# Layer-0 modulation summed on VectorE from strips that GpSimd's queue loads

**Trace summary.** The page is one execution under the profiler, slowest core; times in us unless marked ns, Lnnn a source line. Parts: engine busy times, 40 slices in busy tenths (PEclk is TensorE's granted clock), DMA queues, the critical chain, the costliest instruction groups (busy, mean ns, idle before and its releaser), DMA issues.

```text
span 2020.4 us, 30004 instructions
## 1 busy us (share of the span) xinstructions
PE 1907.1 (94%) x11911; PEld 1638.2 (81%) x11911; DVE 1402.4 (69%) x1912; ACT 977.2 (48%) x1392; POOL 80.7 (4%) x173
## 2 busy tenths in 40 slices
PE   8999999989899999997999987999999999789998
PEld 7988787869488888876999873799989999648997
DVE  3873453636789889797787784587869876646755
ACT  4664401224477777774433545433454445464333
POOL 7000000000000000000000000000000000000000
PEclk9999999989899999997999988999999999899999
DMA  8543432116989999994888630499669957226653
GB/s 247 162 147 126 146 105 84 42 44 249 377 313 355 333 324 355 350 348 161 298 305 292 207 128 21 167 333 326 216 228 325 324 197 242 77 88 210 229 187 105
DMA packets 218567, 442.97 MB, mean 219 GB/s; under 512 B 12940, under 2 KB 163750, under 8 KB 201040
## 3 DMA queue, kind: packets, MB, share of 16 engines
q1 hardware_dynamic: 211888, 424.70, 60.9%
q0 software_dynamic: 6560, 16.63, 2.5%
HBM read 440.16 MB, written 1.14 MB: 218 GB/s over the span
## 4 chain that ended last, share of the span: by engine, by line
PE 66%; DVE 7%; ACT 5%; DMA 2%; issue 1%; SPq 0%; DVEq 0%; ACTq 0%
PE P L810 65%; ACT merged L1772 1%; DVE w_lo L2396 1%; DVE h L2349 1%; ACT w_hi L1806 1%; DVE xs L2349 1%; DMA ring<-in_w_up 1%; DMA ring<-in_ffn_w_up 1%; ACT sparse_slot L1772 1%; ACT proj L1772 1%; ACT st L1772 1%; DVE w_lo L2838 0%; PE P L1431 0%; DVE merged L2342 0%; DMA ring<-in_w_gate 0%
## 5 line engine op out<-in xcount | busy, mean ns | idle before, releaser
L810 PE MATMUL P<-x_parts,w_hi 128*128 128x256 f32 x2496 | 448.4, 282 | 2.7 <-DVE w_lo L2396 2.7
L2396 DVE TENSOR_TENSOR w_lo<-ring,w_hi 128x1024 fp32r<-128x1024 f32 x302 | 352.5, 1220 | 79.4 <-ACT w_hi L1806 78.8
L810 PEld LDWEIGHTS P<-x_parts,w_hi 128*128 128x128 f32 x2496 | 386.2, 188 | 14.2 <-issue 5.2
L810 PE MATMUL P<-w_hi,x_parts 128*128 128x256 f32 (+2 forms) x1504 | 372.6, 334 | 8.6 <-DVE w_lo L2838 4.4
L810 PE MATMUL P<-x_parts,w_lo 128*128 128x256 f32 x1248 | 350.4, 281 | 0.0
L1806 ACT ACTIVATE w_hi<-ring 128x1024 fp32r<-128x1024 f32 x302 | 299.3, 1051 | 99.6 <-DMA ring<-in_ffn_w_down 65.7
L2838 DVE TENSOR_TENSOR w_lo<-ring,w_hi 128x1024 fp32r<-128x1024 f32 x240 | 280.7, 1221 | 32.1 <-ACT w_hi L2045 29.5
L810 PEld LDWEIGHTS P<-w_hi,x_parts 128*128 128x128 f32 x1504 | 256.9, 190 | 43.9 <-issue 12.3
L2045 ACT ACTIVATE w_hi<-ring 128x1024 fp32r<-128x1024 f32 x240 | 240.7, 1052 | 90.1 <-DMA ring<-in_w_up 32.9
L810 PEld LDWEIGHTS P<-x_parts,w_lo 128*128 128x128 f32 x1248 | 235.1, 188 | 0.0
L810 PE MATMUL P<-w_lo,x_parts 128*128 128x256 f32 (+2 forms) x752 | 232.4, 331 | 0.0
(11 more groups left out here) (507 smaller groups left out, 2740.4 us busy)
## 6 DMA issues: line engine op xcount, KB each, us to landing
mod_w<-in_ada_w SPq DMA_DIRECT2D x52, 1024.0 KB, 10.9
ring<-in_ffn_w_up SPq DMA_DIRECT2D x44, 1024.0 KB, 9.9
ring<-in_ffn_w_down SPq DMA_DIRECT2D x44, 1024.0 KB, 5.2
ring<-in_w_in SPq DMA_DIRECT2D x40, 1024.0 KB, 5.8
ring<-in_w_gate SPq DMA_DIRECT2D x40, 1024.0 KB, 5.3
ring<-in_w_up SPq DMA_DIRECT2D x40, 1024.0 KB, 5.3
ring<-in_w_down SPq DMA_DIRECT2D x40, 1024.0 KB, 5.4
ring<-in_ffn_w_gate SPq DMA_DIRECT2D x40, 1024.0 KB, 5.6
```

The costliest lines, as they stand in the source:

```text
L810: return pe.matmul(o, l, r, start=start, stop=stop, **kw)
L2396: dve.tensor_tensor(w_lo[:, slot, c:c + half], ring[:, slot, c:c + half], w_hi[:, slot, c:c + half].bitcast(F32), ALU.subtract).then_inc(s ...
```

**Starting point.**

- median of 3 runs: 2012.97 us (2012.7 to 2013.3)
- profiled execution, own time: 2022.09 us
- span in the trace: 2020.4 us
- mean granted clock of TensorE: 0.97
- TensorE busy, products: 1907.1 us (94%)
- VectorE busy: 1402.4 us (69%)
- ScalarE busy: 977.2 us (48%)
- GpSimd busy: 80.7 us (4%)

**Computes.**

```python
x = first_block(x, ...)              # mixer, layer norm, experts, layer norm
cond = jax.nn.silu(c)                # 1 x 1024
for i in range(2):
    mod = cond @ ada_w[i] + ada_b[i] # 1024 x 9216: 9 chunks of 1024
    sh0, sc0, g0, sh1, sc1, g1, sh2, sc2, g2 = jnp.split(mod, 9, axis=-1)
    ...                              # ffn, attention (sparse, then differential), ffn
```

**Modification.** The 20 modulation units leave the ring. GpSimd's queue loads the same weights as 40 strips (128 rows x 1024 columns, 512 KB) into two buffers that are free during the mixer, each again once its strip is used. VectorE multiplies each strip by its column of `cond` and adds it to a row of sums; after eight strips four small products on TensorE add up the 128 partitions. The strips' steps are spread over the mixer. The tail's merge tiles now use eight regions of PSUM instead of two, and the gates of tiles 2 and 3 are multiplied early. In differential attention the rotation of the keys stands ahead of the wait for the lambda exponential on VectorE, ScalarE takes that exponential ahead of the last values, and TensorE takes the scores of the tile after next behind the transposes.

```diff
-STEPS += [("d_gate",), ("b_pre",)] + [("ada", n) for n in range(2)]
-STEPS += [_MERGE[8]] + [("ada", n) for n in range(2, EARLY_ADA)] + [_MERGE[9], ("d_attn",), _MERGE[10], ("d_intra",)]
+STEPS += [("d_gate",), ("b_pre",), _MERGE[8], _MERGE[9], ("d_attn",), _MERGE[10], ("d_intra",)]
...
+STRIPS_BEHIND = [(_MERGE[1], 1), (_MERGE[2], 3), (("c_out", 0), 1), (_MERGE[3], 1), (_MERGE[4], 2), (_MERGE[6], 1), (("c_out", 2), 2),
+                 (_MERGE[7], 2), (("c_out", 3), 2), (("b_pre",), 1), (_MERGE[9], 1)]
+STRIPS_BEHIND += [(("merge_part", 11 + c // 4, c % 4), 1) for c in range(16) if c != 7]
+STRIPS_BEHIND += [(("merge_part", 15, 1), 1), (_MERGE[16], 1), (_MERGE[17], 1), (STATE_PARTS[1], 1), (STATE_PARTS[3], 2), (STATE_PARTS[5], 1), (STATE_PARTS[8], 1)]
+STRIP_SUMS = _MERGE[5], _MERGE[8], ("merge_part", 12, 3), ("merge_part", 15, 0), STATE_PARTS[9]
...
+            def load_strip(k):
+                if k >= 2:
+                    pool.wait_ge(sem("strip_used"), k - 1)
+                load(strip_in[k % 2], strip_source(A, k), "strip_here%d" % (k % 2))
...
+            pool.wait_ge(sem("proj_out"), 2 * len(PROJ))
+            for k in range(STRIPS + 2):
+                if k < STRIPS:
+                    load_strip(k)
+                if k >= 9 and k % 8 == 1:
+                    store_strips(k // 8 - 1)
...
-            def split_merge(bank, d, g, w):
-
-                if d != 1:
-                    split_gate(bank, d, g)
+            def tail_merge(d):
+
+                if d >= 6:
+                    pe.wait_ge(sem("merged"), TAIL + d - 5)
                 if d == 0:
+                    pe.wait_ge(sem("merged"), TAIL - 1)
+                    for ahead in (0, 2):
+                        split_gate(ahead)
+                    pe.wait_ge(sem("ada_out"), ADA_CHUNKS)
+                    split_gate(3)
                     pe.wait_ge(sem("merged"), TAIL)
-                    split_gate(1 - bank, 1, g)
-                w = tail_weights(w, 512)
-                if d == 0:
+                    split_gate(1)
                     t.see("xm")
+                elif d >= 4:
+                    split_gate(d)
...
-            def p_ada(n):
...
+            def p_strip_sum(c):
+                pe.wait_ge(sem("strip_used"), 8 * c + 8)
+                if c:
+                    pe.wait_ge(sem("ada_out"), c)
+                for j in range(4):
+                    x = mm(P[32 * j:32 * j + 1, STRIP_BANKS[c], 0:256], ones[:, 0:1], strip_sum[:, 256 * j:256 * j + 256])
                 t.tell(x, "ada_used")
...
-                fill_ada(5)
...
-                fill_ada(3)
                 t.see("sorting")
...
-                        scores(n + 2)
-                    if n + 2 < len(units):
                         values(n + 2)
...
                     t.tell(x, "pt")
+                    if n + 2 < len(units):
+                        scores(n + 2)
...
-                values_out(0)
                 a.see("lam_in")
                 f(st[:, 56:58], st[:, 56:58], ACT.Exp, "lam_exp")
+                values_out(0)
...
+            def v_strip(k):
+                half, c, d = k % 2, k // 8, k % 8
+                if k == 0:
+                    v.see("cond")
+                if d == 0 and c:
+                    dve.wait_ge(sem("ada_used"), c)
+                dve.wait_ge(sem("strip_here%d" % half), (16 * 15 if half else 0) + 16 * (k // 2 + 1))
+                column = cols[:, V_C + d:V_C + d + 1]
+                if d == 0:
+                    ts(strip_sum, strip_in[half], column)
+                else:
+                    stt(strip_sum, strip_in[half], column, strip_sum, ALU.mult, ALU.add)
+                v.mark("strip_used")
...
+                for i in range(2):
+                    dve.wait_ge(sem("proj_out"), proj_before[0] + 15 + i)
+                    apply_rope(i, D + 512, 8)
+                    v.mark("roped")
                 v.see("lam_exp")
...
-                for i in range(2):
-                    dve.wait_ge(sem("proj_out"), proj_before[0] + 15 + i)
-                    apply_rope(i, D + 512, 8)
-                    v.mark("roped")
-                low(unit[0], (11,))
```

More of the change, by code:

```diff
@@ L47 @@
 ADA_CHUNKS = 5
[L48 to L56, removed]
+STRIPS = 8 * ADA_CHUNKS
+STRIP_BANKS = 7, 7, 7, 3, 5
 MOD_CHUNKS = {0: [(0, 5), (0, 6), (0, 7), (0, 8)], 2: [(1, 0), (1, 1), (1, 2), (1, 3)], 3: [(1, 4), (1, 5), (1, 6), (1, 7)], 5: [(1, 8)]}
@@ L138 @@
 _put(("b_uw",), [("tail_hi", 0), ("tail_hi", 1), ("tail_hi", 2)])
-_put(("b_o", 3), [("tail_lo", 0), ("tail_lo", 1)])
-STEPS += [("y_parts",), _MERGE[23], ("tail_lo", 2), _MERGE[24], ("tail_hi", 3), ("tail_lo", 3), _MERGE[25], ("tail_hi", 4),
-          ("out_parts", 0), ("tail_lo", 4), _MERGE[26], ("out_parts", 1), _MERGE[27], ("tail_hi", 5), ("out_parts", 2), ("tail_lo", 5), _MERGE[28],
+_put(("b_o", 3), [("tail_lo", 0), ("tail_lo", 1), ("tail_lo", 2)])
+STEPS += [("y_parts",), _MERGE[23], ("tail_hi", 3), ("tail_lo", 3), _MERGE[24], ("tail_hi", 4), _MERGE[25], ("tail_lo", 4),
+          ("out_parts", 0), _MERGE[26], ("out_parts", 1), ("tail_hi", 5), _MERGE[27], ("out_parts", 2), ("tail_lo", 5), _MERGE[28],
@@ new lines @@
+STRIPS_BEHIND += [(("merge_part", 11 + c // 4, c % 4), 1) for c in range(16) if c != 7]
+STRIPS_BEHIND += [(("merge_part", 15, 1), 1), (_MERGE[16], 1), (_MERGE[17], 1), (STATE_PARTS[1], 1), (STATE_PARTS[3], 2), (STATE_PARTS[5], 1), (STATE_PARTS[8], 1)]
+STRIP_SUMS = _MERGE[5], _MERGE[8], ("merge_part", 12, 3), ("merge_part", 15, 0), STATE_PARTS[9]
+_k = 0
+for _step, _count in STRIPS_BEHIND:
+    _put(_step, [("strip", k) for k in range(_k, _k + _count)])
+    _k += _count
+for c, _step in enumerate(STRIP_SUMS):
+    _put(_step, [("strip_sum", c)])
@@ L146, with merge_bank, strip_source @@
 TAIL = 24
 TAIL_PLACE = 1, 3, 2, 0, 1, 2, 3, 0, 2, 1
[L150 to L155, removed]
+TAIL_GATE_UNIT = 0, 2, 3, 5
+TAIL_BRANCH_UNIT = 1, 4
+TAIL_BANKS = 0, 1, 4, 5, 2, 3, 0, 1
+def merge_bank(k):
+    return TAIL_BANKS[k - TAIL] if k >= TAIL else k % 2
+def strip_source(A, k):
+    return A["ada_w_2"][0][k % 8 * 128:k % 8 * 128 + 128, k // 8 * D:k // 8 * D + D]
@@ L196, in weight_loads @@
     projections, out = out, []
[L197 to L201, removed]
+    proj_at, tail_at = [], []
     for step, *which in STEPS:
@@ L214, in weight_loads @@
                 tail_at += range(first, len(out))
-        elif step == "ada":
-            ada(which[0])
     tail_at += range(len(out), len(out) + 4)
     square(A["w_out"][0])
-    for n in range(EARLY_ADA, ADA_UNITS):
-        ada(n)
-    marks = {"moe": len(out), "ada": ada_at, "proj": proj_at, "tail": tail_at}
+    marks = {"moe": len(out), "proj": proj_at, "tail": tail_at}
     out += expert_units()
@@ L311, in build @@
     mod_raw = nc.dram_tensor("modulation_raw", (ADA_CHUNKS * D,), F32, kind="Internal").ap()
[L313 to L320, removed]
     def chunks_ahead(n):
@@ L504, in build @@
         m0.close()
+        strip_sum = rowbc[:, 2, :]
+        strip_in = rowbc[:, 3, :], yT[1][:, :, :].rearrange("p a b -> p (a b)")
         pre_rows = xT[:, :, :].rearrange("p (i t) s -> p i (t s)", i=2)
@@ L579, in _ @@
                 else:
-                    used = "wide_used" if is_wide(n) else "ada_used" if n in marks["ada"] else "unit_used"
+                    used = "wide_used" if is_wide(n) else "unit_used"
                     now = passed[used] + 1
@@ L654, in _ @@
             g.tell(pool.memset(qkv_pad[:, :, 0:3], 0.0), "pads")
-            load(lamb[:, :], A["diff_lambda_2"][0].rearrange("a b -> (a b)").partition_broadcast(128), "pos_here")
-            load(st[:, 60:62].bitcast(I32), A["positions_2"][0].rearrange("(i p) -> p i", p=128), "pos_here",
+            load(lamb[:, :], A["diff_lambda_2"][0].rearrange("a b -> (a b)").partition_broadcast(128), "strip_here1")
+            load(st[:, 60:62].bitcast(I32), A["positions_2"][0].rearrange("(i p) -> p i", p=128), "strip_here1",
                  allow_slow_non_contiguous=True)
@@ L666, in _ @@
             for c, src, n in tiles:
-                load(rowst[c:c + n, :], src, "rows_here")
+                load(rowst[c:c + n, :], src, "strip_here1")
             load(wsm[:, :, 0:8], A["w_in"][0][:, C_BETA:C_BETA + 8].rearrange("(t p) n -> p t n", p=128), "small_here")
@@ L708, in _, with store_strips @@
             g.mark("masks")
[L710 to L717, removed]
+            def load_strip(k):
+                if k >= 2:
+                    pool.wait_ge(sem("strip_used"), k - 1)
+                load(strip_in[k % 2], strip_source(A, k), "strip_here%d" % (k % 2))
+            def store_strips(c):
+                pool.wait_ge(sem("ada_out"), c + 1)
+                pool.dma_start(mod_raw[c * D:c * D + D].rearrange("(j n) -> j n", n=256), ada_row[0:128:32, 0:256]).then_inc(sem("ada_stored"), 16)
+            pool.wait_ge(sem("proj_out"), 2 * len(PROJ))
[4 more added lines that the diff above has]
+                    store_strips(k // 8 - 1)
```

(102 more changed lines are left out.)

**Forecast.** The prediction took TensorE, busy 94% of the span, to bound the kernel. Gains of 3, 5 and 8 us less 4 us of charges gave about -12 us, so 2001 us, between 1992 and 2012.

**Outcome.** New time over old: 1.0221, so slower.

The changed kernel takes 2058.7 us (median of four runs, 2053.57 to 2064.26) against 2013.13 us before: a ratio of 1.0221, 95% interval [1.0188, 1.0253]. It is slower by about 45 us.

The account below looks back on a forecast made before the run.

Parts of the forecast that it names:

- 40 passes are some 49 us that fit into VectorE's idle time; their order is charged with 2 us: VectorE: 40 added passes, some 49 us, fit its idle time; 2 us charged for holding up operations TensorE waits for.
- Consecutive strips make VectorE stand for a load of some 5 us; five such stands cost 25 us: Strip buffers reload only after use; five VectorE stands on the path give about 2022 us; chance of slower 0.08.
- Removing the early products wins nothing, TensorE then waits about 8.8 us: Before the decay chain's end at 255.5 us: without early modulation products TensorE waits about 8.8 us instead of 1.64.
- 2 us for slower products after that wait: TensorE behind the longer wait at 255 us: slower products, charged 2 us.
- The way to the experts gains 3 us: Before the experts: twelve late 1 MB loads no longer precede expert weights; with the shorter sort, about 3 us gained.
- The tail gains 5 us: Mixer's tail: gate products of two more tiles fill TensorE's 3.00 us wait for VectorE; about 5 us gained.
- differential attention 8: Differential attention: rope no longer stands behind the lambda exponential's wait; a 7.67 us wait goes, about 8 us gained.

**Why the prediction was wrong.**

The forecast was 2001 us, faster by 12; measured was 2058.7 us, slower by 45. The main cause is the order of work on VectorE: strips and their reloads stand in front of operations for which TensorE waits. With all reloads left out, the kernel took 2035.9 us (1.0101 times before); with 35 of the 40 passes left out too, 2014.8 us (0.9992 times). So about 24 us are stands for reloaded strips and about 22 us the passes with the waits that they make.

- *40 passes are some 49 us that fit into VectorE's idle time; their order is charged with 2 us.* This step failed: where 2 us were charged, the passes, their reloads and the waits that these make cost about 46 us, by the two runs above. The passes' length was right (VectorE is busy 48 us longer), their idle time was there, but VectorE takes its operations in the order of the program. Passes ahead of the decay chain (19 us of VectorE and ScalarE operations in the mixer, for whose end the products `gl_q,gl_k` wait) move the whole chain. And TensorE's second sum waited for one pass that stood behind the chain, with a merge tile's products shut out behind it. By the traces, 16.5 of the 22 us that the 35 passes cost lie at this place. In the kernel without reloads, putting that one pass ahead of the chain took 9.8 us off; the other 6.7 us are the chain's start behind five passes. In the whole kernel, with the sum one tile later, this stage was 6.9 us shorter (2047.8 us in all).
- *Consecutive strips make VectorE stand for a load of some 5 us; five such stands cost 25 us.* The prediction had this as the strongest way to the other side and gave slower a chance of 0.08. The mechanism was right. That the sum came out, 24.4 us in the trace and about 24 us in time, was luck in part: it was not five stands of 5 us but ten of 2.4 on average, 6.0 at most. It should have been the likeliest case: the diff puts up to three strips behind one step, and there are two buffers.
- *Removing the early products wins nothing, TensorE then waits about 8.8 us.* Right: with five passes only, it waited 8.16 us at that place.
- *2 us for slower products after that wait.* Right at that place: with five passes only, the 16 products behind the wait took 3.78 us, not 2.05, and the stretch from them to the products `gl_q,d_B` 16.2 us at a granted clock of 0.82, before 14.4 us at 1.00. But the sum had half clock (the 1.2 GHz level) nowhere else, and in the changed kernel it came at two more places: behind a pass that made TensorE stand 1.74 us at 445 us (granted clock 0.60 from 445 to 451 us), and from 554 to 593 us, where the granted clock was 0.56, against 0.85 where modulation products filled the waits. The Trainium skill's page "TensorE: Matmul & The Clock Gate", section "HAM oscillation — how this bites in real kernels", tells of a kernel in which a wait for a load put the array back to half rate ahead of every group of products. The trace agrees that waits between groups do this: 3.78 us against 2.05 for the same 16 products, behind 8.16 and 1.64 us of wait.
- *The way to the experts gains 3 us.* Failed: it took 39.5 us, not 38.1. The expert load was no longer what ended the wait, but ScalarE reached its first split only behind its copies of the sorted rows, and those waited for sort products at half clock (3.67 us for 16, before 2.00).
- *The tail gains 5 us, differential attention 8.* By the traces 6.8 and 7.8 us, and the two waits that were to go, 3.00 and 7.67 us, are gone. The new order of the scores in differential attention shows no gain in waits: those for ScalarE's copies fell from 11.1 to 3.4 us, and five new ones in front of the transposes took 8.3 us. That the two stages win time on the whole is not shown: without 35 passes and the reloads the kernel was no faster than before within 0.25%. In that trace 13.9 us were won in the two stages and 7.7 us given back elsewhere; the rest, 6.2 us, is about what the traced execution of before lay over its median (2022.09 against 2016.57 us).

What stays open: in which stage the traced execution of before lost the 9 us by which it lay over its median, and so which stage carries the last 10 us of the 45. Tracing itself is not seen to cost that: the other five traced executions lie at most 0.5 us over the medians of their kernels. What the runs show beside it is the granted clock, 0.970 in that execution; in 24 others of the same kernel whose clock is on record the time goes from 2008.5 us at 0.978 to 2028.8 us at 0.968.

**What to carry to other kernels.**

Idle time of an in-order engine is no room for added work: look at what stands behind each added operation and who waits for that. Background work with two buffers needs a gap of a pass and a load between two uses of one buffer, here 5.5 to 6.3 us where four passes stood one behind the other; if the steps come closer, the stand moves onto the engine that should have done it for free. And before filler products are taken from TensorE, count what their absence does to its clock in the waits that they filled.

**What the runs showed of the hardware.**

A pass over 128x1024 took VectorE 0.75 us as TENSOR_SCALAR with one tensor as input (the first pass of a sum) and 1.28 us as SCALAR_TENSOR_TENSOR with two.

Half rate can come behind a short stand. At one place in the mixer TensorE stood 1.74 us for the operand `b_vn` in all four kernels with 40 passes, and six products of a merge tile soon after took 2.35 to 2.93 us. In the kernel before and in the one with five passes it stood 0.29 us there, and the same six took 1.56 us.
